# Loading late constants during the latent attention instead of at the start

**Profile.** The page is one execution under the profiler, slowest core; times in us unless marked ns, Lnnn a source line. Parts: engine busy times, 40 slices in busy tenths (PEclk is TensorE's granted clock), DMA queues, the critical chain, the costliest instruction groups (busy, mean ns, idle before and its releaser), DMA issues.

```text
span 2102.9 us, 38516 instructions
## 1 busy us (share of the span) xinstructions
PE 1962.4 (93%) x17260; PEld 1447.4 (69%) x17260; DVE 831.5 (40%) x1335; ACT 634.5 (30%) x1064; POOL 63.2 (3%) x103
## 2 busy tenths in 40 slices
PE   6999889898999999888889999999999999999998
PEld 5544344445875444444459988879988998878997
DVE  3111111104641111111155546875545554776552
ACT  2000000004430000000054436664435443665441
POOL 0000000000000000000020000010000000011000
PEclk8999999998999999999999999999999999999999
DMA  9999999997569999999965545336545555424551
GB/s 390 425 427 426 427 427 427 427 427 287 221 243 420 426 426 426 426 427 427 427 270 211 181 160 183 135 116 211 186 173 200 193 180 180 158 101 175 185 189 65
DMA packets 57058, 599.80 MB, mean 285 GB/s; under 512 B 6576, under 2 KB 6832, under 8 KB 9776
## 3 DMA queue, kind: packets, MB, share of 16 engines
q1 hardware_dynamic: 55728, 593.79, 71.0%
q10 hardware_dynamic: 1152, 3.41, 0.6%
HBM read 596.12 MB, written 1.05 MB: 284 GB/s over the span
## 4 chain that ended last, share of the span: by engine, by line
PE 73%; DMA 16%; DVE 6%; issue 2%; ACT 2%; POOL 0%; DVEq 0%; SPq 0%; POOLq 0%; ACTq 0%
PE PS L538 14%; PE PS L540 14%; PE PS L539 14%; PE PS L681 14%; DMA RING<-in_w_down 14%; PE PS L651 7%; PE PS L709 2%; PE PS L626 2%; DMA WK<-in_w_down 2%; DVE SPLIT L1876 1%; PE PS L547 1%; ACT JK L1360 1%; PE PS L604 0%; DVE WK L2139 0%; DMA RING<-in_pm 0%
## 5 line engine op out<-in xcount | busy, mean ns | idle before, releaser
L1876 DVE TENSOR_TENSOR SPLIT<-RING,SPLIT 128x2048 fp32r<-128x2048 f32 (+2 forms) x178 | 399.9, 2257 | 181.9 <-ACT SPLIT L1366 181.8
L681 PE MATMUL PS<-RING,WK 128*32 128x512 f32 x800 | 359.1, 603 | 49.1 <-DMA RING<-in_w_down 27.5
L538 PE MATMUL PS<-HTH,SPLIT 128*128 128x256 f32 x1344 | 383.9, 286 | 0.0
L540 PE MATMUL PS<-HTH,SPLIT 128*128 128x256 f32 x1344 | 380.3, 283 | 0.0
L539 PE MATMUL PS<-HTL,SPLIT 128*128 128x256 f32 x1344 | 380.3, 283 | 0.0
L1366 ACT ACTIVATE SPLIT<-RING 128x2048 fp32r<-128x2048 f32 (+2 forms) x178 | 333.5, 1888 | 78.3 <-DMA RING<-in_units 77.4
L681 PEld LDWEIGHTS PS<-RING,WK 128*32 128x32 f32 x800 | 84.9, 111 | 286.6 <-issue 255.0
L538 PEld LDWEIGHTS PS<-HTH,SPLIT 128*128 128x128 f32 x1344 | 257.8, 192 | 1.9 <-issue 1.3
L539 PEld LDWEIGHTS PS<-HTL,SPLIT 128*128 128x128 f32 x1344 | 257.9, 192 | 0.5
L540 PEld LDWEIGHTS PS<-HTH,SPLIT 128*128 128x128 f32 x1344 | 257.8, 192 | 0.0
L1511 ACT ACTIVATE WK<-PS 128x128 f32<-128x128 f32 x64 | 17.8, 278 | 710.6 <-PE PS L651 706.0
(11 more groups left out here) (323 smaller groups left out, 2088.9 us busy)
## 6 DMA issues: line engine op xcount, KB each, us to landing
RING<-in_units SPq DMA_DIRECT2D x171, 1024.0 KB, 4.8
RING<-in_w_up SPq DMA_DIRECT2D x54, 2048.0 KB, 36.4
RING<-in_w_down SPq DMA_DIRECT2D x52, 2048.0 KB, 34.5
RING<-in_w_gate SPq DMA_DIRECT2D x44, 2048.0 KB, 34.4
WK<-in_w_gate SPq DMA_DIRECT2D x20, 2048.0 KB, 35.8
WK<-in_w_up SPq DMA_DIRECT2D x10, 2048.0 KB, 39.7
WK<-in_w_down SPq DMA_DIRECT2D x10, 2048.0 KB, 32.6
RING<-in_units SPq DMA_DIRECT2D x4, 768.0 KB, 15.1
```

What stands on the lines that cost most here:

```text
L538: pe.matmul(out, ll, rh, start=start, stop=False)
L540: return pe.matmul(out, lh, rh, start=False, stop=stop)
L681: t = pe.matmul(PS[32 * i:32 * i + 32, 4 + h, :], mo.HE[:, pb, 32 * f:32 * f + 32], v[:, c, 512 * h:512 * h + 512], start=f == 0, stop=f == 3)
L1876: dv.tensor_tensor(unit_part(u, 1), loaded(u), unit_part(u, 0).bitcast(F32), ALU.subtract).then_inc(s_lo, 1)
```

**Starting point.**

| what | value |
|---|---|
| median of 3 runs | 2103.39 us (2101.13 to 2105.05) |
| the profiled execution's own time | 2104.84 us |
| its span | 2102.9 us |
| PE busy | 1962.4 us (93% of the span) |
| DVE / ACT / POOL busy | 831.5 / 634.5 / 63.2 us |
| HBM read | 596.12 MB, 284 GB/s over the span with the writes |
| chain that ended last | PE 73%, DMA 16%, DVE 6%, issue 2%, ACT 2% |

**Reference program.**

```python
def first_block(x, ...):                       # x: 1 x 256 x 1024
    for l in range(2):
        if l == 0:
            x = x + pool_mixer(rms_norm(x, pool_norm[0]), pool_w[0], pool_b[0], pool_scale[0])
        else:
            k_nope, k_rope, v = shared_kv(x, kv_in_norm, w_dkv, kv_norm, w_uk, w_uv, cos, sin)
            x = x + mla_attention(rms_norm(x, attn_norm[0]), k_nope, k_rope, v,
                                  wq_down[0], q_norm[0], wq_up[0], wo[0], cos, sin)
        x = x + hier_moe(rms_norm(x, ffn_norm[l]), ...)   # 32 experts, each 3 x 1024 x 512 weights
    return rms_norm(x, final_norm)

def second_block(x, ...):                      # two layers
    for l in range(2):
        g = norm_gains[l]
        x = x + 0.5 * _rmsnorm(_swiglu(_rmsnorm(x, g[0]), ffn_w_in[l, 0], ffn_w_out[l, 0]), g[1])
        x = x + _rmsnorm(_mixer(_rmsnorm(x, g[2]), mix_w_in[l], mix_w_out[l], ...), g[3])
        x = x + 0.5 * _rmsnorm(_swiglu(_rmsnorm(x, g[4]), ffn_w_in[l, 1], ffn_w_out[l, 1]), g[5])
    return x
```

**Change tried.** The vectors, the constants and the pooling matrices are stored in another order or form, so that the first columns are the ones read early. At the start only 365 of 921 columns of `VE` and 416 of 2080 columns of `CS` are loaded; `pm` shrinks from 2048 to 1536 columns (the half that no matmul read is gone); and the row `final` isn't loaded. The other columns of `CS` and `VE` and the row `final` are loaded during mla, behind its fifth unit and ahead of its sixth. Readers of what comes late wait for it. One column is 512 bytes over the 128 partitions.

```diff
-for _n, _w in [("pool_norm", 8), ("kv_in", 8), ("attn", 8), ("ffn0", 8), ("ffn1", 8),
-               ("ng00", 8), ...
+for _n, _w in [("pool_norm", 8), ("kv_in", 8), ("attn", 8), ("ffn0", 8), ("ffn1", 8), ("kv_norm", 2), ("q_norm", 3),
+               ("rw0", 320), ("rw1", 320),
...
-NVEC = _o
+NVEC, NVEC0 = _o, VEC["rw1"][0]
...
+for _n, _w in [("ident", 128), ("tri", 128), ("ones", 128), ("iota", 32), ("swap", 128), ("cos", 256), ("sin", 256),
+               ("mask", 384), ("caus", 128), ("sel", 512)]:
...
-NCST = _o
+NCST, NCST0 = _o, CST["swap"][0]
...
-            sp.dma_start(VE[:, :], W["vec"]).then_inc(s_ve, 16)
-            sp.dma_start(CS[:, :], W["cst"]).then_inc(s_cs, 16)
+            sp.dma_start(VE[:, 0:NVEC0], W["vec"][:, 0:NVEC0]).then_inc(s_ve, 16)
+            sp.dma_start(CS[:, 0:NCST0], W["cst"][:, 0:NCST0]).then_inc(s_cs, 16)
...
                     if i >= EARLY or STAGES[k - 1][:3] != "moe":
                         load_slab(sp, name)
+                    if stage == "mla" and i == 4:
+                        sp.wait_ge(s_ve, 16)
+                        sp.wait_ge(s_cs, 16)
+                        sp.wait_ge(s_first, 64)
+                        sp.dma_start(CS[:, NCST0:NCST], W["cst"][:, NCST0:NCST]).then_inc(s_cs, 16)
+                        sp.dma_start(VE[:, NVEC0:NVEC], W["vec"][:, NVEC0:NVEC]).then_inc(s_ve, 16)
+                        sp.dma_start(RB[:, 2, :], row_of("final")).then_inc(s_first, 16)
                 if stage == "pool":
                     for n, dst in (("pool_b", RB[:, 0, :]), ("pool_scale", RB[:, 1, :]), ("r0", RR[:, 0:40]),
-                                   ("r1", RR[:, 40:80]), ("final", RB[:, 2, :])):
+                                   ("r1", RR[:, 40:80])):
...
-            M = slab("pm")[:, 0:2048].rearrange("p (b g t) -> p b g t", b=2, g=4)
+            M0 = slab("pm")[:, 0:1024].rearrange("p (g t) -> p g t", g=4)
+            M1 = slab("pm")[:, 1024:1536].rearrange("p (g t) -> p g t", g=4)
...
+            pe.wait_ge(s_ve, 16 + 16 * l)                 # pe_moe
...
                     if c == 6:
                         pe.wait_ge(s_lata, 1)
+                        pe.wait_ge(s_cs, 32)              # pe_mla, ahead of the matmul with swap
...
+                ac.wait_ge(s_ve, 32)                      # ScalarE, entry of ffn00
+                dv.wait_ge(s_ve, 32)                      # VectorE, entry of ffn00
...
-                        dv.wait_ge(s_first, 80)           # VectorE, pool
+                        dv.wait_ge(s_first, 64)
...
+                dv.wait_ge(s_first, 80)                   # VectorE, the product with the row final
...
+                dv.wait_ge(s_cs, 32)                      # VectorE, mla, ahead of cos
```

More of the change, by code:

```diff
@@ L30 @@
 _o = 0
-for _n, _w in [("pool_norm", 8), ("kv_in", 8), ("attn", 8), ("ffn0", 8), ("ffn1", 8),
[2 rows of a table removed]
+for _n, _w in [("pool_norm", 8), ("kv_in", 8), ("attn", 8), ("ffn0", 8), ("ffn1", 8), ("kv_norm", 2), ("q_norm", 3),
+               ("rw0", 320), ("rw1", 320),
+               ("ng00", 8), ("ng02", 8), ("ng04", 8), ("ng10", 8), ("ng12", 8), ("ng14", 8), ("yg0", 8), ("yg1", 8),
                ("cw0", 16), ("cw1", 16), ("cb0", 4), ("cb1", 4), ("gb0", 2), ("gb1", 2),
[1 row of a table removed]
                ("gw0", 64), ("gw1", 64)]:
@@ L38 @@
     _o += _w
-NVEC = _o
+NVEC, NVEC0 = _o, VEC["rw1"][0]
 CST = {}
 _o = 0
-for _n, _w in [("ident", 128), ("tri", 128), ("ones", 128), ("caus", 128), ("mask", 384),
-               ("cos", 256), ("sin", 256), ("iota", 32), ("sel", 512), ("swap", 128)]:
+for _n, _w in [("ident", 128), ("tri", 128), ("ones", 128), ("iota", 32), ("swap", 128), ("cos", 256), ("sin", 256),
+               ("mask", 384), ("caus", 128), ("sel", 512)]:
     CST[_n] = (_o, _w)
     _o += _w
-NCST = _o
+NCST, NCST0 = _o, CST["swap"][0]
 ROWS = {}
@@ L566, in pe_pool @@
                     c = 2 * g + cc
-                    pe.matmul(PS[:, g, cc * 256:cc * 256 + 256], XS[:, 0, c * 128:c * 128 + 128], M[:, 0, g, :],
+                    pe.matmul(PS[:, g, cc * 256:cc * 256 + 256], XS[:, 0, c * 128:c * 128 + 128], M0[:, g, :],
                               start=True, stop=False)
                     pe.matmul(PS[:, g, cc * 256 + 128:cc * 256 + 256], XS[:, 1, c * 128:c * 128 + 128],
-                              M[:, 1, g, 128:256], start=False, stop=True).then_inc(s_pg, 1)
+                              M1[:, g, :], start=False, stop=True).then_inc(s_pg, 1)
                 if g == 1:
@@ L2649, in constants @@
             pm[t // 128, t % 128, g, t] -= 1.0
-    return cst, np.ascontiguousarray(pm.transpose(1, 0, 2, 3).reshape(128, 2048))
+    return cst, np.concatenate([pm[0].reshape(128, 1024), pm[1][:, :, 128:256].reshape(128, 512)], 1)
 def layouts(a):
```

**After the run.** About level: a run takes 0.23% less time than it did.

The changed kernel takes 2097.56 us (median of 13 runs, 2095.85 to 2100.78), the kernel before beside it 2101.12 us (13 runs, 2099.79 to 2106.41). The ratio is 0.9977, with a 95% interval of 0.9967 to 0.9986, so the change saves 4.8 us by the ratio (2.9 to 6.9 us) and 3.6 us by the two medians. The execution profiled after took 2100.78 us, with a span of 2099.0 us. It is the slowest of its 13, so the two traces are compared place by place and not by their ends.

The account below looks back on a forecast made before the run. The prediction took the saturated DMA stream (426 GB/s) to bound the kernel through the first expert stage. Removing 1.92 MB saves 4.5 us and the bytes put back cost nothing: 2103.4 - 4.5 = 2098.9 us, range 2095.5 to 2102.2.

Parts of the forecast that it names:

- The DMA stream sets the end of the first expert stage: Start to end of first expert stage: gapless DMA at 426 GB/s sets the pace; bytes removed ahead bring the end forward.
- 1.92 MB at 426 GB/s are 4.5 us: Ahead of the experts: columns of vectors, constants and pooling matrices plus one row leave the stream, saving 4.5 us.
- The earlier pool stage isn't counted on its own: Pool stage's first matmul, waiting until 12.4 us, starts earlier, but the experts follow the stream; no further gain counted.
- The 1.66 MB put back in the latent attention cost nothing: Latent attention: 3.9 us of stream put back, DMA busy 0.44, first reader some 20 us behind the loads; counted as nothing.
- The second expert stage moves as a whole: Second expert stage: it starts from slots that the attention frees and shifts as a whole; no size of its own.
- 2098.9 us in all: Whole kernel: 2103.4 - 4.5 = 2098.9 us; chances 0.58 faster by over 0.2%, 0.37 within it.
- The way to a slower time: Expert stream gated by TensorE's slots, nothing gained, sixth unit 3.9 us late: 2107.3 us; slower by over 0.2% given 0.05.

Follow-up runs that it names:

- the kernel with the late pool stage: The changed kernel with the pool stage's two broadcast rows (1.05 MB) issued ahead of the pooling matrices, no byte more or less; 2100.11 us, 0.9989 of the kernel before.

**Why the prediction was right, and where it was off.**

The cause of the gain is that 1.92 MB were taken out of a saturated DMA stream ahead of the first expert stage. With 1.66 MB of them loaded at the start again, behind the loads of the pool stage, the kernel took 0.9999 of the time before (2102.15 us); with 3.03 MB of unread loads added ahead of the experts it took 1.0037 (2109.35 us), and weights late in the stage came 7.31 us later, for 7.1 us by the bytes.

- **The DMA stream sets the end of the first expert stage.** Right. The stream ran at 425 to 427 GB/s before and after, and the down weights of a late expert start their matmuls at 460.14 us instead of 463.88 us. The Trainium skill, "DMA: Bandwidth & Descriptors", section "Where 436 GB/s comes from", gives the SBUF ports a ceiling of 435 GB/s. The trace agrees: the stage runs at 98% of that. The same section has the HBM side bind such loads at about 358 GB/s; here the measurement decides, 426 GB/s with one core running.
- **1.92 MB at 426 GB/s are 4.5 us.** The mechanism was right and the term too large: the stream was ahead by 3.74 us. The sum took the stream to be busy without a gap from the start, from a stretch that begins at 50 us. The two views of the first 20 us, the line of totals, the kernel before first:

```profile
DMA packets 1585, 6.49 MB, mean 325 GB/s; under 512 B 424, under 2 KB 424, under 8 KB 1188
...
DMA packets 1558, 6.26 MB, mean 313 GB/s; under 512 B 419, under 2 KB 675, under 8 KB 1315
```

  Not all of this time is paid for by bytes: with fewer bytes to move, the changed kernel's rate fell, so it did not fill all of the time set free. These 0.23 MB are 0.54 us at the steady rate, most of the 0.8 us that were missing. Why the rate fell was not tried.
- **The earlier pool stage isn't counted on its own.** Right. It started at 10.07 us instead of 12.49 us. With that start kept and the bytes put back, the first expert began 3.1 us earlier than before and nothing was gained.
- **The 1.66 MB put back in the latent attention cost nothing.** Right. The constants landed near 508 us and were first read at 526.78 us, TensorE had no wait for a DMA between 505 and 612 us, and that stretch from norm to norm took 100.80 us, for 100.98 before.
- **The second expert stage moves as a whole.** Right within the scatter. The late norm at its end moved by 2.75 us in the profiled pair and the last norm of the program by 4.31 us, on either side of the 3.74 us of the stream. Stages with the same work differ by such amounts between executions, as the clock and the stops of TensorE below show.
- **2098.9 us in all.** Measured were 2097.56 us, with the kernel before at 2101.12 us in the same comparison rather than the 2103.39 us of its first three runs that the sum started from. The forecast difference of 4.5 us lies inside the measured 2.9 to 6.9 us. That the sum came within 1.3 us is in part luck: its starting value was 2.3 us above the later median, its gain 0.9 us above the 3.6 us between the medians, and the two misses offset each other. The ratio saves 0.23%, with an interval of 0.14% to 0.33%, so the runs don't settle whether the kernel is faster by over 0.2% or within it, to which the forecast gave 0.58 and 0.37.
- **The way to a slower time** (slots that TensorE frees gate the stream, and the sixth unit comes late) didn't happen: the DMA engines moved 425 GB/s from 50 to 160 us after the change, at a busy share of 1.01, and from 505 to 612 us none of TensorE, ScalarE and VectorE shows a wait for a DMA.

**What to carry to other kernels.**

Where a stage is fed by a saturated DMA stream, a byte ahead of it in the queue costs about what the stream's rate says, whichever engine seems to wait (here 3.7 us for 4.5 us by the bytes, and 7.3 for 7.1): list what is loaded before the stage and is not read until a later one, and load it where the DMA engines stand idle. Starting an engine earlier in front of such a stage need not buy anything: 3.1 us here bought none. Judge so small a gain by when the same late weights arrive in both traces, and by many runs; ends of single executions scatter by as much as the gain.

**What the runs showed of the hardware.**

- **While a few very small packets pass, the stream falls below 100 GB/s for about 1.5 us.** The two router rows (the `RR` loads, read in the experts' routing) are 160 bytes to each of 128 partitions. While they pass, in the changed kernel from 13.5 to 15 us, the DMA view shows this:

```profile
DMA packets 182, 0.12 MB, mean 81 GB/s; under 512 B 167, under 2 KB 167, under 8 KB 179
## 3 DMA queue, kind: packets, MB, share of 16 engines
q1 hardware_dynamic: 182, 0.12, 25.0%
```

  Of 182 packets 167 are under 512 bytes, and the engines are busy for 25% of that time at 81 GB/s; the slice of 1.5 us ahead of it ran at 382 GB/s. The kernel before has the same hole (56 GB/s in the slice from 16.5 to 18 us), so it is no part of the gain. The Trainium skill, "DMA: Bandwidth & Descriptors", section "Specifications", asks for at least 512 bytes in a transfer for the full rate; the trace agrees, in that the rate falls where such packets pass. Which of the two, the size or something that the small rows wait for, leaves the engines idle was not tried.

- **At another granted clock the same matmuls take 1.7 us more.** Behind a wait for weights of 2.28 us, the 16 down matmuls of one expert took 7.03 us in the kernel before. Behind one of 2.29 us, those of the same expert took 8.72 us in the kernel with the late pool stage. The windows view of the matmuls of that line, in two places of the kernel before (columns: PE, PEld, the granted clock, DMA share, GB/s):

```profile
463.50:473.00 9.50, 7.03 (x16) 1.67 (x16) 1.00 1.00 426
403.00:413.00 10.00, 8.72 (x16) 1.95 (x16) 0.83 1.00 428
```

  The clock was 1.00 of full speed (2.4 GHz) in one and 0.83 on average in the other, so part of that stretch ran at the lower level of 1.2 GHz; in the kernel with the late pool stage it was 0.81 from 462 to 471 us. In all three, TensorE had waited 2.3 to 2.4 us for weights before. A slow block ahead of a wait for weights can be made up for by a shorter wait; behind the last such wait, some 40 us ahead of the stage's end, it goes into that end.

- **TensorE stops inside a run of equal matmuls, for a time that differs between executions.** Behind the last wait for weights of the first expert stage it stands still twice, and the profile shows nothing that it waits for. The second stop, in the kernel before and in the kernel with the bytes put back behind the pool stage's loads:

```profile
493.86 3.21 PE L651 MATMUL PS<-RING,WK 128*32 128x128 f32 x55 [3.30 <-issue]
...
494.21 1.74 PE L657 MATMUL PS<-RING,WK 128*32 128x128 f32 x56 [1.48 <-issue]
```

  The stop is 1.82 us shorter in the second kernel, and behind it the clock stayed at 1.00, where it had been 0.68 from 490 to 506 us in the kernel before: some 55 matmuls of one line took 1.74 us instead of 3.21 us. I read so, without a run of its own, that the norm behind the expert stage came 2.78 us earlier in that profiled execution, though its weights came no earlier. What TensorE waits for in these stops was not tried.
